# A fused decoder layer on eight cores: a chunked first block, later key and value weights, a shorter projection tail and GpSimd's table products first

**Profiler page.** The page is one execution under the profiler, slowest core; times in us unless marked ns, Lnnn a source line. Parts: engine busy times, 40 slices in busy tenths (PEclk is TensorE's granted clock), DMA queues, the critical chain, the costliest instruction groups (busy, mean ns, idle before and its releaser), DMA issues. The chain is left out here.

```text
span 914.3 us, 13534 instructions; the slowest of 8 cores (904.5 to 914.3 us)
## 1 busy us (share of the span) xinstructions
PE 794.0 (87%) x4995; PEld 653.6 (71%) x4995; DVE 545.1 (60%) x1082; ACT 452.2 (49%) x883; POOL 271.7 (30%) x442
## 2 busy tenths in 40 slices
PE   1779999999999999999998989939599579794797
PEld 1778989888888888888885867528495344482684
DVE  3458887573674674673664832447344769846854
ACT  4789888365465364364355433627354311026431
POOL 0122228400588887700000000004950465000300
PEclk9999999999999999999999989968786778797899
DMA  8665533321412412303062301066457621520322
GB/s 234 180 191 178 179 105 104 115 76 61 136 56 87 130 55 92 126 16 101 32 182 81 115 28 29 30 178 227 146 161 217 160 66 27 144 99 20 118 90 110
DMA packets 69710, 102.49 MB, mean 112 GB/s; under 512 B 10490, under 2 KB 58834, under 8 KB 68986
## 3 DMA queue, kind: packets, MB, share of 16 engines
q1 hardware_dynamic: 69644, 101.63, 36.6%
HBM read 81.39 MB, written 19.62 MB: 110 GB/s over the span
## 5 line engine op out<-in xcount | busy, mean ns | idle before, releaser
L767 PE MATMUL tok_ps<-w_hi,x_hi 128*128 128x512 f32 (+2 forms) x512 | 199.2, 389 | 5.7 <-DVE w_lo L1047 3.0
L768 PE MATMUL tok_ps<-w_lo,x_hi 128*128 128x512 f32 (+2 forms) x512 | 193.4, 378 | 0.0
L769 PE MATMUL tok_ps<-w_hi,x_lo 128*128 128x512 f32 (+2 forms) x512 | 192.5, 376 | 0.0
L744 PE MATMUL ch_ps<-x_hi,w_hi 128*128 128x256 f32 (+1 forms) x432 | 131.0, 303 | 20.8 <-DVE w_lo L1047 18.5
L745 PE MATMUL ch_ps<-x_lo,w_hi 128*128 128x256 f32 (+1 forms) x432 | 124.1, 287 | 0.0
L746 PE MATMUL ch_ps<-x_hi,w_lo 128*128 128x256 f32 (+1 forms) x432 | 123.9, 287 | 0.0
L767 PEld LDWEIGHTS tok_ps<-w_hi,x_hi 128*128 128x128 f32 (+1 forms) x512 | 94.5, 185 | 27.1 <-DVE w_lo L1047 3.3
L931 ACT ACTIVATE z<-tok_ps,rs 128x1024 f32<-128x1024 f32 (+2 forms) x38 | 33.9, 908 | 154.4 <-PE tok_ps L769 121.0
L769 PEld LDWEIGHTS tok_ps<-w_hi,x_lo 128*128 128x128 f32 (+1 forms) x512 | 94.6, 185 | 21.7 <-issue 0.3
L768 PEld LDWEIGHTS tok_ps<-w_lo,x_hi 128*128 128x128 f32 (+1 forms) x512 | 94.8, 185 | 20.9 <-issue 0.5
L1095 DVE SCALAR_TENSOR_TENSOR xc<-yaT_xa,few,xc 128x256 f32<-128x256 f32 x144 | 83.2, 581 | 30.2 <-ACT xc L900 26.7
(11 more groups left out here) (374 smaller groups left out, 1635.3 us busy)
## 6 DMA issues: line engine op xcount, KB each, us to landing
x_raw<-in_xT SPq DMA_DIRECT2D x16, 1024.0 KB, 7.8
x_tok<-in_x_tok SPq DMA_DIRECT2D x32, 512.0 KB, 5.3
mid_u_all<-z SPq DMA_DIRECT2D x32, 128.0 KB, 2.0
s_cache<-in_w_out SPq DMA_DIRECT2D x8, 512.0 KB, 10.4
mid_v_all<-z SPq DMA_DIRECT2D x20, 192.0 KB, 2.1
mid_kT_all<-kT_stage SPq DMA_DIRECT2D x20, 192.0 KB, 3.7
v_tiles<-mid_v_all SPq DMA_DIRECT2D x20, 192.0 KB, 4.6
s_uh<-mid_u_all SPq DMA_DIRECT2D x4, 896.0 KB
```

Source lines behind the costliest of these rows:

```text
L744: pe.matmul(out, w_hi[:, k, cols], xh[:, k, 0:n], start=(k == 0), stop=False)
L767: pe.matmul(out, xh, w_hi[:, k, c0:c1], start=(k == 0), stop=False)
L768: pe.matmul(out, xh, w_lo[:, k, c0:c1], start=False, stop=False)
L769: last = pe.matmul(out, xl, w_hi[:, k, c0:c1], start=False, stop=(k == KT - 1))
```

**Starting point.**

| | us |
|---|---|
| median of 3 runs | 918.89 (915.27 to 921.25) |
| profiled execution | 917.12 |
| its slowest core's span (core 2) | 914.3 |
| spans of the 8 cores | 904.5 to 914.3 |
| projection, first matmul to barrier | 18.5 to 616 |
| attention | 616 to 716 |
| state space | 716 to 818 |
| its gate and the output product | 818 to 914.3 |

**Reference program.**

```
h = rms_norm(x) @ w_in                     # xa ga (384) | u gb (256) | q k v gc (384 each)
# 1 RG-LRU:     xc = causal_conv4(xa); gates = block-diagonal matmuls of xc; h_t = a_t h_(t-1) + b_t
#               ya = silu(ga) * h
# 2 S5:         complex diagonal state space over u, GELU, a gated linear unit -> yb
# 3 attention:  6 heads of 64, q and k RMS-normed, windows (128,1) (512,4) (2048,16) with ALiBi,
#               combined by their log-sum-exp, times silu(gc) -> yc
y = concat(rms_norm(ya), rms_norm(yb), rms_norm(yc))   # gain og = out_norm_g
x + y @ w_out                              # and the conv, LRU, SSM and k/v states as outputs
```

**Change tried.**

1. **Block 0 in chunks.** x(0) comes as four DMAs of two of its eight row groups (256 KB each), each followed by the two xa pieces that it meets (384 KB together). `x_hi` and `x_lo` of block 0 are made in four parts, between the weight parts, and PE waits per part. On the host, x is laid out block by block (8 KB contiguous per partition where there were 8 rows of 1 KB) and the weights part by part, so that the u and gb loads are contiguous as well.
2. **Later k and v weights.** The k/v pieces are loaded and split in blocks 2 to 5 where it was blocks 0 to 3 (`kv_pieces`); `ssm_tables` on POOL waits for the last of them as before.
3. **Shorter tail.** The norm of ya leaves the projection: `gate` writes the unnormed product into `yaT`. In `ssm()` ACT squares all of it (128x1560), PE sums it in two halves (`sum_squares(0)`, `(1)`, three matmuls of 128x260 each), ACT takes Ln and then Exp with scale -0.5, DVE multiplies (`norm_ya`). The final waits of SP for its stores move into attention's DVE stream, and three state stores are issued earlier in block 17.
4. **Table products first.** POOL's six products (`state_weights`) no longer stand at tile 6: two come at the end of the projection, once the last tokens' product is done, four at the start of attention, ahead of the waits for the key loads. Their buffers move to places that are free in both phases.

The diff, cut ("..." marks what is left out):

```diff
+        def kv_pieces(b):
+            n = KV_PIECES * (b - FIRST_KV + KT // KV_PIECES)
+            return pieces(0, 2)[n:n + KV_PIECES] if 0 <= n < KT else []
...
             pool.wait_ge(par_loaded, 48)
             pool.wait_ge(w_split, pieces(0, 2)[-1] + 1)
             table_steps.append(ssm_tables(nc, pool, T, i32, x_tmp, tab4, falling, size, chain, sines, inverted))
+            pool.wait_ge(z_done, last_tile(OWN_S) + 1)
+            state_weights(nc, pool, keep, early, 0, WEIGHTS_EARLY)
...
-                sp.dma_start(staged(i), t["w_own" if phase else "w_hist"][:, k, cols]).then_inc(loaded_by(i), 16)
+                sp.dma_start(staged(i), part_of(i // 24, i % 24 // KT)[:, i % KT]).then_inc(loaded_by(i), 16)
             def load_x(b):
-                if b >= 1:
-                    wait_split(sp, b - 1)
-                sp.dma_start(x_raw[:], t["xT"][:, :, b * TB:(b + 1) * TB]).then_inc(x_loaded, 16)
+                sp.dma_start(x_raw[:], t["xT"][:, b]).then_inc(x_loaded, 16)
...
-            load_x(0)
-            for i in XA_PIECES:
-                load_piece(i)
-            sp.dma_start(u_raw, t["w_hist"][:, :, slice(*PARTS[1])]).then_inc(u_loaded, 16)
+            for j in range(KT // 2):
+                ks = slice(2 * j, 2 * j + 2)
+                sp.dma_start(x_raw[:, ks], t["xT"][:, 0, ks]).then_inc(x0_loaded[j], 16)
+                two = (spare[:, 2 * j * D_LRU:2 * (j + 1) * D_LRU].rearrange("p (k n) -> p k n", k=2) if 2 * j < XA_IN_RING
+                       else xa_rest)
+                sp.dma_start(two, part_of(0, 0)[:, ks]).then_inc(xa_loaded[2 * j], 16)
+            sp.dma_start(u_raw, part_of(0, 1)).then_inc(u_loaded, 16)
             load_tokens(0)
             load_x(1)
...
-                if b < KT // KV_PIECES:
-                    for i in pieces(0, 2)[KV_PIECES * b:KV_PIECES * (b + 1)]:
-                        load_piece(i)
+                if b == OWN0:
+                    sp.wait_ge(ch_out, LT * (SAMPLE + 1))
+                    sp.dma_start(t["conv_p"], xa[:, (HB - 1) % 2, :, TB:]).then_inc(state_out, 16)
+                    sp.dma_start(t["conv_s"], xa_s[:, :, TS:]).then_inc(state_out, 16)
+                    sp.wait_ge(carried, HB)
+                    sp.dma_start(t["lru_p"], carry[:]).then_inc(state_out, 16)
+                for i in kv_pieces(b):
+                    load_piece(i)
...
             far_loads(sp, t, early)
-            for s in range(SUB):
-                last = max(v for v in BLOCK_OF if slot(v) == s)
-                sp.wait_ge(z_stored[s], z_stored_until(last))
-                sp.wait_ge(k_stored[s], k_outs_until(last))
-            sp.wait_ge(state_out, 64)
...
                     if b == 0 and c == 0:
+                        pe.wait_ge(x0_lo, k // 2 + 1)
                         pe.wait_ge(w_split, XA_PIECES[k] + 1)
                     pe.matmul(out, w_hi[:, k, cols], xh[:, k, 0:n], start=(k == 0), stop=False)
...
-            def sum_squares(b):
-                m = b - OWN0
-                pe.wait_ge(y_squared, LT * (m + 1))
-                take_turn(inv_root, m + 1)
-                for c in range(LT):
-                    last = pe.matmul(row_ps[:, 0:width(b)], ones[:], gate_sig(b, c), start=(c == 0), stop=(c == LT - 1),
-                                     skip_group_check=True)
-                last.then_inc(ss_done, 1)
...
-                if b == OWN0 + 1:
-                    sum_squares(OWN0)
-            sum_squares(OWN_S)
             turn(last_tile(OWN_S))
...
-            def y_squares(b):
-                act.wait_ge(gated, LT * (b - OWN0 + 1))
-                for c in range(LT):
-                    act.activation(gate_sig(b, c), gate_in(b, c), ACT.Square).then_inc(y_squared, 1)
-            def y_root(b):
-                act.wait_ge(ss_done, b - OWN0 + 1)
-                if b > OWN0:
-                    act.wait_ge(finished, b - OWN0)
-                act.activation(inv[:, 0:width(b)], row_ps[:, 0:width(b)], ACT.Sqrt, scale=1.0 / D_LRU, bias=eps[:]).then_inc(inv_root, 1)
             act.wait_ge(gain_loaded, 16)
-            x_high(0)
-            for i in XA_PIECES + U_PIECES:
+            for i in XA_PIECES:
+                if i % 2 == 0:
+                    act.wait_ge(x0_loaded[i // 2], 16)
+                    act.activation(hi(0)[:, i:i + 2], x_raw[:, i:i + 2], ACT.Copy).then_inc(x0_hi, 1)
+                weight_hi(i)
...
+                    v.wait_ge(state_out, 48)
+                n, at = width(b), (b - OWN0) * TB
                 for c in range(LT):
                     v.wait_ge(dve, done[c])
-                    v.tensor_tensor(gate_in(b, c), gate_in(b, c), conv_out(b, c), ALU.mult).then_inc(gated, 1)
-            def finish(b):
-                n, at = width(b), (b - OWN0) * TB
-                v.wait_ge(inv_root, b - OWN0 + 1)
-                v.wait_ge(dve, after(v.reciprocal(inv[:, 0:n], inv[:, 0:n])))
-                v.wait_ge(state_out, 48)
-                for c in range(LT):
-                    last = v.scalar_tensor_tensor(yaT[:, c, at:at + n], gate_in(b, c), vec[:, 4, c:c + 1], inv[:, 0:n], ALU.mult, ALU.mult)
-                last.then_inc(finished, 1)
...
+def state_weights(nc, pool, keep, early, a, b):
+    x12, down_c = keep["tables"]["x12"], keep["tables"]["down_c"]
+    wv, weighed = early["wv"], early["weighed"]
+    part = early["cache"][:, 1, 0:GROUPS * CH * GC].rearrange("p (g c e) -> p g c e", g=GROUPS, c=CH)
+    X1, X2 = over(x12[:, 0], CH), over(x12[:, 1], CH)
+    re, im = (down_c[:, x].rearrange("p g (c o) -> p g c o", o=1).broadcast_to([P, GROUPS, CH, GC]) for x in range(2))
+    steps = ((wv[:, 0], X1, re, ALU.mult), (part, X2, im, ALU.mult), (wv[:, 0], wv[:, 0], part, ALU.add),
+             (wv[:, 1], X1, im, ALU.mult), (part, X2, re, ALU.mult), (wv[:, 1], wv[:, 1], part, ALU.subtract))
+    for n in range(a, b):
+        if n:
+            pool.wait_ge(weighed, n)
+        nc.gpsimd.tensor_tensor(*steps[n]).then_inc(weighed, 1)
...
+            state_weights(nc, pool, keep, early, WEIGHTS_EARLY, 6)
             pool.wait_ge(first_loaded, 16)
             pool.wait_ge(near_loaded, 16)
             pool.wait_ge(far_loaded, 48)
...
-                if tile.u == len(TILES) // 3 + SLOTS:
-                    into_state()
...
+            for j in range(SUB):
+                last = max(v for v in BLOCK_OF if slot(v) == j)
+                dve.wait_ge(keep[f"z_stored{j}"], z_stored_until(last))
+                dve.wait_ge(keep[f"k_stored{j}"], k_outs_until(last))
             def visit(tile, back):
+                if tile is not None and tile.u == UNROLL - 1:
+                    dve.wait_ge(keep["state_stored"], 64)
...
+            sp.dma_start(ya_gain[:], t["lru_vec"][:, 4]).then_inc(ya_gain_loaded, 16)
...
+            def sum_squares(n):
+                if n == 0:
+                    pe.wait_ge(ya_squared, 1)
+                    pe.wait_ge(ya_set, 2)
+                    pe.wait_ge(pre, 1)
+                else:
+                    pe.wait_ge(ya_log, n)
+                for c in range(LT):
+                    last = pe.matmul(s1_ps[:, 0:half], ones[:], y_sq[:, c, n * half:(n + 1) * half], start=(c == 0), stop=(c == LT - 1))
+                last.then_inc(ya_summed, 1)
...
+            sum_squares(0)
             pe.wait_ge(rr_im, 3 * len(RR_IM))
             for b in range(FOUR):
                 if b == 0:
                     within(2)
                     within(3)
                 out(b)
+                if b == 0:
+                    sum_squares(1)
...
+            act.wait_ge(sample.q_masked, PAIRS)
+            act.activation(y_sq.rearrange("p c n -> p (c n)"), yaT.rearrange("p c n -> p (c n)"), ACT.Square).then_inc(ya_squared, 1)
+            act.wait_ge(ya_set, 2)
+            def inverse(n):
+                act.wait_ge(ya_summed, n + 1)
+                if n:
+                    act.wait_ge(ya_normed, n)
+                act.activation(y_inv, s1_ps[:, 0:half], ACT.Ln, scale=1.0 / D_LRU, bias=s_eps[:]).then_inc(ya_log, 1)
+                act.wait_ge(ya_log, n + 1)
+                act.activation(y_inv, y_inv, ACT.Exp, scale=-0.5).then_inc(ya_inv, 1)
+            inverse(0)
+            inverse(1)
...
+            def norm_ya(n):
+                v.wait_ge(ya_inv, n + 1)
+                v.wait_ge(ya_gain_loaded, 16)
+                for c in range(LT):
+                    at = slice(n * half, (n + 1) * half)
+                    last = v.scalar_tensor_tensor(yaT[:, c, at], yaT[:, c, at], ya_gain[:, c:c + 1], y_inv, ALU.mult, ALU.mult)
+                last.then_inc(ya_normed, 1)
...
                 through(b)
+                if b == 1:
+                    norm_ya(0)
             for x in range(2):
                 last = v.tensor_tensor(h_last[:, x], z[:, :, OC], cs[:, x, :, OC], ALU.mult)
             last.then_inc(last_h, 1)
+            norm_ya(1)
...
+def by_part(w):
+    return np.concatenate([w[:, :, a:b].reshape(P, -1) for a, b in PARTS], 1)
...
```

(12 more changed lines are left out.)

108 lines of the change are left out of this document (52 added, 56 removed).

**Effect.** The edit saved 1.5% of the run time.

The changed kernel took 904.20 us (median; 899.84 its fastest) against 917.51 of the kernel before, measured beside it: a ratio of 0.985 (95% interval 0.9815 to 0.9885). Measured again later beside the experiments (e12), it came to 0.9805 (0.9783 to 0.9826). So it is 1.5 to 2% faster, 14 to 18 us, where I had forecast 24 of the profiled execution; the first interval lies wholly under 2%, the second takes in 2%. Some executions run slower, with the cores of one die at a lower granted clock: the ratios leave these out, the medians in us take them in. The profile shown is of an execution of 899.84.

A forecast was written before the change was run, and what follows sets the result against it. PE was taken as full from 165 to 480 us, so gains lay in the start, seam, attention and state space: -4 - 3.9 - 7.4 + 3.5 - 12.4 = -24.2 from 917.12 gives 892.9, stated 893.5; own range 886 to 900, wide 882 to 906.

The forecast's parts named there:

- rival 1: Start: chunked loads complete no sooner, so the start gains nothing and the k/v move half; 899.5 us, 13 in 100.
- Part 1: Start: x(0)'s split ends 3.8 us earlier and moves the unshortened 8.9 us chain to block 1; -4 us.
- Part 2: First blocks: later k/v pieces remove -2.5, -2 and -1.9, with +2.5 returned in later blocks; -3.9 us.
- Part 3a: Projection's tail: waits and norm work of 11.0 us go, two POOL products slowing DVE cost 3.6; -7.4 us.
- Part 3b: State space: norm of ya costs PE's two sums, 3.1 us, and 0.4 for a DMA issue; +3.5 us.
- The case with that drain: State space: two table loads add 2.8 us by the skill's rule, about +5.9, whole 896; 1 in 10.
- Part 4: Attention: PE's `k_tiles` stall and its low-clock aftermath, 14.3 us, go, less 1.9 given back; -12.4 us.
- the 1.9 given back for o's stores: Attention: faster visits meet the o buffers earlier, so one DVE wait for o's stores returns, 1.9 us.
- rival 2: Attention: another wait appears, o stores taking 5.8 us or tile 4's keys late; +4 to +6, 899 us, 14 in 100.
- Rival 4: Attention: PE could stay at the low clock over the whole phase; ten more such tiles +38, 932 us, 3 in 100.
- Two of the signs that I had written down for being wrong: Block 1 starting at 41 as before; DVE operations between the two POOL products and the barrier at twice their time or more.

The follow-up runs named there:

- e12: The changed kernel itself, unaltered, measured again beside e9 and two other follow-up kernels on their chip; ratio 0.9805 to the kernel before.
- e7: Changed kernel with six small loads (88 KB) ahead of block 0's tokens, gate weights and `qk_gain` later with semaphores of their own; ratio 0.9795 to the kernel before.
- e1: Changed kernel with x(0) again as one load, converted and split at once; ratio 0.9806 to the kernel before.
- e2: Changed kernel with all eight small loads, identity to `qk_gain`, moved ahead of block 0's tokens; ratio 0.9856 to the kernel before.
- e3: Changed kernel with the k/v pieces back in blocks 0 to 3; ratio 0.9812 to the kernel before.
- e5: Changed kernel with none of POOL's six products at the projection's end, all six at the start of attention; ratio 0.9894 to the kernel before.
- e9: Changed kernel with three POOL products at attention's start and one after each key copy for tiles 5, 6 and 7; ratio 0.9807 to the kernel before.
- e4: Changed kernel with the norm's two sums in PE's wait ahead of `into_state(0)`, then Ln, Ln, Exp, Exp; ratio 0.9787 to the kernel before.
- e6: Kernel before with only POOL's six products moved from tile 6 to the start of its attention stream; ratio 0.9963 to the kernel before.

**Why the prediction came out as it did.**

The direction held, and so did the wide range, 882 to 906. The forecast's own range, 886 to 900, holds the profiled execution (899.84) but not the median (904.20), and rival 1 with its 899.5 is nearer to both than 893.5. The size was too large by 6 to 10 us. Parts 1 and 2 fell short by 5.4 to 6.4 and the tail by 2.6 to 3.4, and 2.3 came behind the barrier where I had put nothing; attention and the norm came out 3.5 to 4.2 better than their terms. That the misses partly cancel is luck.

- **Part 1, the start (-4): wrong.** The step that failed is "what moves is its start, with the end of x(0)'s split". SP did issue the small loads 4 us sooner (`qk_gain` at 20.55, before 24.59), but it took 10.5 us to land where it had taken 7.8, so 1.4 was left. The DMA engines' busy share from 18 to 24 us is 0.93 to 1.04; that the load was late for this is argued. Behind the longer idle time PE's clock was low, 2.3 us on a group of matmuls on which block 1 hangs; in e7, without the wait, the group is at full clock on all cores. The chain from ACT's release to block 1, which I had put at 8.9, took 11.1 here (31.05 to 42.16). That is rival 1 with a mechanism that I hadn't named. e1 shows the chunks to be worth nothing to block 1, e2 that the bytes in front matter and e7 that taking 0.8 MB out from in front brings block 1 forward by 3 to 4 us.
- **Part 2, k/v pieces (-3.9): wrong.** The trace shows -2.5 by block 2, as reckoned, and it is all returned by block 8. The step that failed is "+2.5, less than was removed": I had put the return at 2.5 against 6.4, while e3 shows nothing left of the 3.9, to within the 1 to 2 us by which the start varies. Within parts 1 and 2 together the table has -1.5 to -2.5 for -7.9.
- **Part 3a, the tail (-7.4): too large by 3.** Without the products the stretch falls by 8.2 (e5), so 11.0 was too much; that 6.75, 1.28, 1.53 and 1.4 partly overlap is argued. The two products cost 4.2 (183.8 to 179.6; 3.4 against e12's 183.0) for 3.6. The Trainium skill's rule in "SBUF — State Buffer", section "SBUF: two separate sides", that the loser waits for the whole instruction, fits the product on two SBUF operands, which ends with POOL's; the operation with a scalar, which has one such operand, was held in the same way, and the section counts operations in a two-port mode among the lockers too. Whether this one is in such a mode, no run here shows. That it is no way to win time here (e9) was not in the prediction.
- **Part 3b, the norm (+3.5): the sum was near (+1.4 to +2.1 in the state space) and the place wrong.** I took PE for the pace; ACT is, since none of its table loads came ahead of the wait. The rest of the bill, 1.7, came behind the barrier, where I had cost nothing. e4 gets both back. The rows show 1.28 for a load and the activation 0.01 to 0.02 behind it (787.65 and 788.95), so the drain that the Trainium skill's "ScalarE: Activation LUTs", section "What ACT_TABLE_LOAD costs", adds was not seen. (The case with that drain was put at +5.9; 3.5 and the 2.8 named there make 6.3.)
- **Part 4, attention (-12.4): right in mechanism, 2 short.** Stall and low clock came to 15.5 before (10.4 and the 5.1 by which the next tile was late), for the 14.3 that I had added up without PE's turns (2.77 for 1.48); 14.5 went. Of the 1.9 given back for o's stores at most 1.0 came. e6 shows that the order alone, with all six in a row, gives 2.5 in the kernel before, and e5 gives 7.1 with the same order in the changed one, so the order isn't all of it. The 14.5 with six in a row needs POOL's head start, and its cost in the tail is what pays for it; e9's core 0 shows that without the late stores the gaps would do as well.
- **The rivals.** Rival 1 happened. Of rival 2, the margin for tile 4's keys shrank to 0.4 us but held. Rival 4, the low clock throughout, did not happen. Two of the signs that I had written down for being wrong did appear: block 1 at 42.2 on this core, and DVE's operations at over twice their time (2.12 for 0.53) beside the products.

That the low clock costs 1.7 us in the gate is shown by e4, and by core 6 against the seven other cores of the changed kernel. That PE's idle time at the barrier lowers it is argued from the order of events. It can't be the idle time alone, since core 6 waits 1.72 as well and keeps the high level. Why two measurements of the same kernel gave 0.985 and 0.9805 stays open.

**What to carry to other kernels.**

An engine that is let start earlier without what it needs next only waits in the middle, and here TensorE came back from that wait at half its clock (0.50): look at what the first idle stretch after the new start is for. Small loads that one semaphore counts together are as late as the last of them; split them by first use, as e7 did. A wait that is moved to another engine is still there: when its old cover is shortened, it becomes the bound, as the stores did in e5 and e9.
